# The last input tiles of a stage's first product, taken behind tiles of the next products

**Profile.** The page is one execution under the profiler, slowest core; times in us unless marked ns, Lnnn a source line. Parts: engine busy times, 40 slices in busy tenths (PEclk is TensorE's granted clock), DMA queues, the critical chain, the costliest instruction groups (busy, mean ns, idle before and its releaser), DMA issues.

```text
span 381.7 us, 8961 instructions; the slowest of 8 cores (372.9 to 381.7 us)
## 1 busy us (share of the span) xinstructions
PE 358.5 (94%) x3138; PEld 338.8 (89%) x3138; DVE 290.9 (76%) x748; ACT 215.9 (57%) x482; POOL 164.2 (43%) x353
## 2 busy tenths in 40 slices
PE   5999997999999999989999999799999999989981
PEld 5998386988999999979999999799999999979980
DVE  1477898464998898889895888363998898888862
ACT  2334631675666556678885553174666566678730
POOL 1176957064763243334513555252773444430011
PEclk9869996999999999999999999899999999989996
DMA  7999999577999999999997999678999999995002
GB/s 175 329 302 346 331 316 273 158 218 249 277 297 302 313 305 302 307 293 349 338 331 242 307 329 328 229 222 287 300 314 307 316 310 319 310 322 206 3 2 58
DMA packets 30956, 103.27 MB, mean 271 GB/s; under 512 B 4576, under 2 KB 6240, under 8 KB 30816
## 3 DMA queue, kind: packets, MB, share of 16 engines
q1 hardware_dynamic: 28736, 100.56, 82.9%
q10 hardware_dynamic: 2176, 2.15, 2.3%
HBM read 101.85 MB, written 0.84 MB: 269 GB/s over the span
## 4 chain that ended last, share of the span: by engine, by line
PE 74%; POOL 9%; issue 5%; DVE 4%; ACT 4%; DMA 2%; DVEq 0%; SPq 0%; POOLq 0%; ACTq 0%
PE psum L408 35%; PE psum L428 25%; PE psum L437 12%; DMA x_all<-x_in 2%; POOL conv L817 2%; PE psum L458 2%; ACT tap L608 1%; POOL sumsq L866 1%; DVE w_lo L1162 1%; POOL hv L883 1%; POOL tap_sum L817 1%; POOL hidden L891 1%; POOL a_in L828 1%; POOL hv L881 1%; DVE conv_out L1122 0%
## 5 line engine op out<-in xcount | busy, mean ns | idle before, releaser
L408 PE MATMUL psum<-xg,ring 128*128 128x138 f32 (+3 forms) x1024 | 140.1, 292 | 3.5 <-DMA ring<-slabs 1.9
L408 PEld LDWEIGHTS psum<-xg,ring 128*128 128x128 f32 x1024 | 130.6, 195 | 5.0 <-DMA ring<-slabs 2.1
L1162 DVE SCALAR_TENSOR_TENSOR w_lo<-ring,w_hi 128x1024 f16<-128x1024 f32 x104 | 130.0, 1269 | 0.0
L651 ACT ACTIVATE w_hi<-ring 128x1024 fp32r<-128x1024 f32 x104 | 107.5, 1047 | 4.9 <-PE psum L428 2.7
L428 PE MATMUL psum<-x_split,w_hi 128*128 128x272 f32 (+1 forms) x480 | 75.5, 299 | 0.0
L428 PEld LDWEIGHTS psum<-x_split,w_hi 128*128 128x128 f32 x480 | 63.7, 188 | 0.1
L428 PE MATMUL psum<-hidden,w_hi 128*128 128x272 f32 (+1 forms) x352 | 59.8, 307 | 2.7 <-POOL hidden L891 2.7
L881 POOL TENSOR_TENSOR result<-silu,factor 128x104 f32<-128x104 f32 (+1 forms) x44 | 19.2, 436 | 78.3 <-ACT silu L740 70.7
L428 PEld LDWEIGHTS psum<-hidden,w_hi 128*128 128x128 f32 x352 | 48.5, 193 | 3.5 <-POOL hidden L891 3.5
L437 PE MATMUL psum<-x,w_lo 128*128 128x136 f16 (+1 forms) x480 | 39.0, 223 | 0.0
L687 ACT ACTIVATE conv_out<-conv_in,const 128x136 f32<-128x136 f32 (+1 forms) x52 | 20.9, 401 | 32.0 <-DVE conv_in L1114 30.6
(11 more groups left out here) (110 smaller groups left out, 450.3 us busy)
## 6 DMA issues: line engine op xcount, KB each, us to landing
ring<-slabs SPq DMA_DIRECT2D x188, 512.0 KB, 6.8
mix_w<-mix ACTq DMA_DIRECT2D x1, 828.0 KB, 13.6
hv<-xv_in SPq DMA_DIRECT2D x1, 768.0 KB, 12.6
x_all<-x_in SPq DMA_DIRECT2D x4, 168.0 KB, 7.3
y<-xg SPq DMA_DIRECT2D x2, 201.0 KB, 3.8
ln_v_rows<-lnv ACTq DMA_DIRECT2D x1, 384.0 KB, 9.4
bias_s<-bs ACTq DMA_DIRECT2D x1, 276.0 KB, 15.0
const<-consts ACTq DMA_DIRECT2D x1, 258.0 KB, 7.1
```

Of the source, the lines that this page charges most:

```text
L408: last = nc.tensor.matmul(psum[:, bank(*key), 0:n], tile(FIRST_TILE[key] + k), rhs(k), start=k == 0, stop=k == ks - 1)
L651: nc.scalar.activation(w_hi[:, s % SPLIT_DEPTH, :], slab(n), ACT.Copy, scale=W_SCALE).then_inc(w_hi_ready, 1)
L1162: dve.scalar_tensor_tensor(w_lo[:, i, :], slab(SPLIT_SLABS[s]), W_SCALE, w_hi[:, i, :].bitcast(F32), ALU.mult, ALU.subtract).then_inc(w_lo ...
```

**Timings so far.**

| what | before |
|---|---|
| profiled execution: its own time / span of the slowest core | 383.58 us / 381.7 us |
| spans of the 8 cores | 372.9 to 381.7 us |
| granted TensorE clock, slowest core (mean) | 0.959; others 0.967 to 0.983 |
| busy PE, PEld | 358.5 us (94%), 338.8 us (89%) |
| busy DVE, ACT, POOL | 290.9 us (76%), 215.9 us (57%), 164.2 us (43%) |
| chain that ended last, by engine | PE 74%, POOL 9%, issue 5%, DVE 4%, ACT 4%, DMA 2% |
| DMA | 103.27 MB, mean 271 GB/s |

**Computes.**

```python
def rmsnorm(x, g):
    return x * lax.rsqrt(jnp.mean(x * x, axis=-1, keepdims=True) + EPS) * g

def mixer_c(h, past_c, w_in, conv_w, w_out):              # D_MODEL = 1024
    bg, cg, hx = jnp.split(h @ w_in, 3, axis=-1)
    hc, new_past_c = causal_dwconv(cg * hx, past_c, conv_w)
    return (bg * hc) @ w_out, new_past_c

def conv_ffn(h, past_f, w_up, conv_w, w_down):            # D_FF = 2816
    g, up = jnp.split(h @ w_up, 2, axis=-1)
    gc, new_past_f = causal_dwconv(g, past_f, conv_w)
    return (jax.nn.silu(gc) * up) @ w_down, new_past_f

for l in range(2):
    y = mixer(rmsnorm(x, norm_mix[l]))
    x = x + y
    y, _ = conv_ffn(rmsnorm(x, norm_ffn[l]), ...)
    x = x + y
```

**Patch.** Only TensorE's order of matmuls changes, and with it the points at which banks are asked for and semaphores raised. `product` can take a part of its tiles; `highs` and `lows` are the two halves of `split_product` for one slab. In each ConvFFN the last of the 8 tiles of `g` 0 is taken behind the highs of the first seven tiles of `up` 0. In the down products, tiles 20 and 21 of product 0 are taken behind tiles 0 to 9 of product 1. In `outc`, products 0, 1 and 2 first take 7 tiles each and then their last tile each. No other engine's program is changed.

```diff
-            def product(key, rhs, n, before=None):
-                bank_free(key)
+            def product(key, rhs, n, before=None, tiles=None):
                 ks = K_TILES[key[0]]
-                for k in range(ks):
+                tiles = tiles or range(ks)
+                if tiles[0] == 0:
+                    bank_free(key)
+                for k in tiles:
                     slab_ready(FIRST_TILE[key] + k)
                     if before:
                         before(k)
                     last = nc.tensor.matmul(psum[:, bank(*key), 0:n], tile(FIRST_TILE[key] + k), rhs(k),
                                             start=k == 0, stop=k == ks - 1)
-                last.then_inc(tile_done, 1)
+                if tiles[-1] == ks - 1:
+                    last.then_inc(tile_done, 1)
+
+            def highs(key, both, tiles, ready=None, used=1):
+                ks, first, o = K_TILES[key[0]], FIRST_TILE[key], begin(*key)
+                if tiles[0] == 0:
+                    bank_free(key)
+                n = (first + tiles[0]) // 8
+                pe.wait_ge(w_hi_ready, SPLIT[n] + 1)
+                for k in tiles:
+                    at = (first + k) % 8 * P
+                    if ready:
+                        ready(k)
+                    high = nc.tensor.matmul(psum[:, bank(*key), 0:2 * (T - o)], w_hi[:, SPLIT[n] % SPLIT_DEPTH, at:at + P],
+                                            both[:, k, :, o:T], start=k == 0, stop=k == ks - 1)
+                if used:
+                    high.then_inc(w_hi_used, used)
+
+            def lows(key, half, tiles, ready=None):
+                first, o = FIRST_TILE[key], begin(*key)
+                n = (first + tiles[0]) // 8
+                pe.wait_ge(w_lo_ready, SPLIT[n] + 1)
+                for k in tiles:
+                    at = (first + k) % 8 * P
+                    if ready:
+                        ready(k)
+                    low = nc.tensor.matmul(psum[:, bank(*key), 0:T - o], w_lo[:, SPLIT[n] % SPLIT_DEPTH, at:at + P],
+                                           half[:, k, o:T], start=False, stop=False, skip_group_check=True)
+                if tiles[-1] == K_TILES[key[0]] - 1:
+                    low.then_inc(tile_done, 1)
...
             def ffn(l):
                 norm = 2 * l + 1
-                for j in range(FF):
-                    product(("g", l, j), main(NORM_AT[norm]), T - NORM_AT[norm],
-                            (lambda k: pe.wait_ge(xg_ready, KD * norm + k + 1)) if j == 0 else None)
+                gate, up = ("g", l, 0), ("up", l, 0)
+                gained = lambda k: pe.wait_ge(xg_ready, KD * norm + k + 1)
+                split_there, half_there = x_there(norm)
+                product(gate, main(NORM_AT[norm]), T - NORM_AT[norm], gained, range(KD - 1))
+                highs(up, x_split, range(KD - 1), split_there, used=0)
+                product(gate, main(NORM_AT[norm]), T - NORM_AT[norm], gained, range(KD - 1, KD))
+                highs(up, x_split, range(KD - 1, KD), split_there)
+                lows(up, x16, range(KD), half_there)
+                rms(norm, frames(NORM_AT[norm]))
+                for j in range(1, FF):
+                    product(("g", l, j), main(NORM_AT[norm]), T - NORM_AT[norm])
                     if j == 1:
                         spread("rms%d" % norm)
-                    split_product(("up", l, j), x_split, x16, *(x_there(norm) if j == 0 else ()))
-                    if j == 0:
-                        rms(norm, frames(NORM_AT[norm]))
-                for m in range(KD):
-                    split_product(("down", l, m), hidden, hidden16,
-                                  *(hidden_there(l) if m == 0 else ()))
+                    split_product(("up", l, j), x_split, x16)
+
+                first, second = ("down", l, 0), ("down", l, 1)
+                hidden_split, hidden_half = hidden_there(l)
+                for tiles in (range(0, 8), range(8, 16)):
+                    highs(first, hidden, tiles, hidden_split)
+                    lows(first, hidden16, tiles, hidden_half)
+                early, late, other = range(16, FF - 2), range(FF - 2, FF), range(0, 24 - FF)
+                highs(first, hidden, early, hidden_split, used=0)
+                lows(first, hidden16, early, hidden_half)
+                for tiles in (other, range(other.stop, other.stop + 8)):
+                    highs(second, hidden, tiles, used=0)
+                    lows(second, hidden16, tiles)
+                highs(first, hidden, late, hidden_split, used=2)
+                lows(first, hidden16, late, hidden_half)
+                at = other.stop + 8
+                while at < FF:
+                    tiles = range(at, min(at + 8, FF))
+                    highs(second, hidden, tiles, used=int(len(tiles) == 8))
+                    lows(second, hidden16, tiles)
+                    at = tiles.stop
+                for m in range(2, KD):
+                    split_product(("down", l, m), hidden, hidden16)
...
-            for m in range(KD):
-                product(("outc", m), lambda k: hv[:, k, NORM_AT[3]:T], T - NORM_AT[3],
-                        (lambda k: pe.wait_ge(result_ready, UNIT_C + k + 1)) if m == 0 else None)
+            for tiles in (range(KD - 1), range(KD - 1, KD)):
+                for m in range(3):
+                    product(("outc", m), lambda k: hv[:, k, NORM_AT[3]:T], T - NORM_AT[3],
+                            (lambda k: pe.wait_ge(result_ready, UNIT_C + k + 1)) if m == 0 else None, tiles)
+            for m in range(3, KD):
+                product(("outc", m), lambda k: hv[:, k, NORM_AT[3]:T], T - NORM_AT[3])
```

**Effect.** The edit saved 1.4% of the run time.

The changed kernel took 375.68 us in the median of 4 runs, against 384.09 us of the kernel before in the same number (374.93 and 379.41 at the lowest). The ratio to the kernel before is 0.9864, 95% interval 0.9818 to 0.991: faster, by less than 2% over the whole interval. Beside the experiments it was timed again: ratio 0.9814, interval 0.9777 to 0.9851. The two intervals overlap; the two ratios stand for 5 and 7 us.

The account below looks back on a forecast made before the run. The prediction took TensorE to bound the kernel in every stage touched. It summed 2.4 + 2.5 + 0.3 = 5.2 us of stops and counted 1.5 us more for the clock, giving 376.0 us, range 372.3 to 379.8.

Parts of the forecast that it names:

- The outc term: At outc, TensorE's 2.5 us wait for its last input would be filled by passes of products 1 and 2: 2.5 us.
- The down term: At the two down stages, 2.4 of the 2.7 us of waits for the last two hidden tiles would come back.
- The gate term: At the first gate product, 0.3 us would come back from a TensorE wait of 0.4 us.
- The clock term: Clock falls behind the outc and second down stops, costing 1.7 and 1.2 us, might go too; half counted, 1.5 us.
- The feared side: Both down stages: w_lo and later w_hi release stop TensorE again, clock falls, about 385 us; slower by over 2%: 0.02.

**Why the prediction came out right in its time, and which steps were off.**

**The cause of the measured outcome** is that three stops of TensorE, at outc and in the two down stages, were filled with matmuls that had to run anyway. TensorE bounds these stages, so that time came back whole. Measured between fixed matmuls of TensorE, without any fall of its clock, the stretch with outc went from 57.6 to 54.9 us, that with the layer-0 down products from 113.25 to 111.85 and that with the layer-1 ones from 108.85 to 107.6, 5.4 us on each of eight cores. The rest came from the granted clock, which no longer fell behind these stops: 3.3 us on the slowest core. With outc's order alone the kernel took 0.989 of its time, with the down products' alone 0.9893, and each had its own share of these gains and not the other's. The full change took 0.9864, and 0.9814 in a second session: 5 and 7 us.

**The outc term, 2.5 us, was right, and a little small.** The gain was 2.7 us. A stop costs more than the idle time shown: the matmuls of outc start 0.114 us apart but last 0.278 us each in the profile, so across a stop the overlap of two neighbours, 0.16 us, is lost as well. The two cores whose clock didn't fall there had been idle for 2.44 and 2.56 us, and they gained 2.7 and 2.8 us. The Trainium skill's page "TensorE: Matmul & The Clock Gate", section "Step-by-step: what each phase is for", says the same in general: the drain of one matmul overlaps the fill of the next. The trace agrees, with 0.114 us from start to start of matmuls that last 0.278 us.

**The down term, 2.4 of 2.7 us, was near in size (the gain was 2.65 us), by errors that cancel, which is luck.** The prediction checked that `w_lo` (the float16 remainder of a weight slab, made by VectorE) would be there in time for the slab next in turn; it was, and for the one behind it too. But it looked no further: TensorE was now 1.3 us ahead, and the third slab, which VectorE makes only after it has read the first down product, came late. Two new stops of 0.20 and 0.37 us took the waits from 2.7 to 0.6 us, not to the 0.3 forecast. Against that, idle time understates these stops as well. Taken from start to start of the matmuls around them, less the usual spacing, the four old stops cost 3.5 us on a core whose clock did not fall, and the matmul behind each pair of them held up the next by 0.1 us; the two new stops cost 0.9 us. The new order also has one more turn from highs to lows and back in each stage, at an estimated 0.09 us from the spacings (behind such a turn the second high starts 0.21 us after the first, elsewhere 0.125 us). That makes 3.5 + 0.2 - 0.9 - 0.2 = 2.6 us of the 2.65 measured. When VectorE made the third slab before the read, both new stops went and the two stretches shrank by 0.37 and 0.52 us.

**The gate term, 0.3 us, failed.** The step was to count the wait of 0.4 us ahead of the last tile of the first gate product as time that high matmuls of the `up` product could use. Six of the seven could, but the one of tile 6, put in front too, waits for GpSimd's half of that tile's split, which is as late. With this part of the change alone TensorE took 5.32 us from the first gate matmul to the first statistics matmul of layer 0, where it had taken 5.25 us: 0.07 us lost.

**The clock term, 1.5 us as half of what the falls cost, rested on the right mechanism with too low a share.** The slowest core lost 1.7 us behind outc and 1.6 us behind the layer-1 down stop, and all of it came back. The prediction read 1.7 and 1.2; the 1.2 came from a stretch of 3 us in which the clock was at 0.61, but the 3 us ahead of it were at 0.82 already. Cores that were held at 0.81 through the whole first ConvFFN left out, the clock fell behind the outc stop on 15 of 22 profiled cores where the stop was there, and behind a down stop in 8 of 44 cases; where the stops had been taken away or filled with matmuls whose result nobody reads, it never did, in 36 and 72 cases. Filling the stops with matmuls whose result nobody reads, and changing nothing else, brought the clock back but not the stop: outc's remaining 114 matmuls took 13.28 us in place of 14.95, the three stretches were as long as before without a fall, and the kernel took 0.998 of its time (interval 0.9952 to 1.0007). The same page of the Trainium skill, section "What's actually happening", says that a monitor gates the array's clock by how busy TensorE has recently been, in a cycle that isn't tied to the kernel's start; the trace agrees as far as it goes, with falls behind the same outc stop on 6 of 8 cores of one execution and none on the other 2.

**Why a correct 3.3 us of falls isn't simply added.** On the profiled executions the sum closes: the slowest core of before spent 283.0 us in the three stretches and that of after 274.3, 8.7 us less, 5.4 of stops and 3.3 of falls; 0.9 us went the other way ahead of them, 0.2 us more came at the end, and the span fell by 8.0. But the time is that of the slowest of eight cores, and which one that is depends also on falls ahead of anything the change touches: between 15 and 67 us the granted clock was 0.87 on the slowest core of before, and between 15 and 59 us 1.00 on two cores of after, and the first ConvFFN's first statistics matmul starts anywhere from 81.3 to 90.2 us. By how often the falls came, their mean cost was 15/22 of 1.7 us and 8/44 of 1.6 us twice, 1.7 us a core; with the 5.4 us that makes 7.1. The prediction's 6.7 us below its starting point of 382.7 sits there, partly by luck: half of what it had read as the falls' cost happened to be near that mean. The first session's ratio says less, 5.2 us, from three executions of the changed kernel.

**The feared side showed by half.** The prediction's strongest way to a slower kernel was that `w_lo` and the later release of `w_hi` would stop TensorE again in both down stages, and that the clock would fall behind the new stops. The stops for `w_lo` did come, 0.6 us in all, though from VectorE's order and not from its rate, as they went when one slab was made earlier. The clock fell behind none of them, in 44 cases. No stop for `w_hi` and none for a weight transfer appeared in these stages, and the stretch behind outc isn't longer for outc's head start (108.8 to 108.9 us with outc's order alone, as before).

**What to carry to other kernels.**

Read a stop of the bounding engine as idle time, plus the overlap of two neighbouring instructions, plus what the clock does behind it; and look for the last in several cores, since one core shows one draw. Before moving work into a stop, follow the inputs of that work too, and two or three pieces beyond it: the head start reaches the next producer's queue, and there a mere order of instructions can give some of it back. To tell what a stop costs from what the clock costs, fill it with matmuls that nobody reads, and measure the distance between two fixed instructions on that engine rather than the whole span.

**What the runs showed of the hardware that wasn't expected.**

- Distances between fixed matmuls with the same stops agree to 0.15 us over eight cores and several kernels (to 0.35 us where outc's stop, 2.2 to 2.7 us long, lies between them), and the falls of the clock add steps of nearly one size: 1.6 us behind the down stops of either layer, 1.7 us behind outc's.
- A stop of 1.1 to 1.2 us, right behind one of 0.3 us or less, was at times enough for the granted clock to go down to the lower level (1.2 GHz of 2.4) for a while (8 of 44); one of 2.2 to 2.7 us did so more often than not (15 of 22). With stops of 0.6 us or less at these places it wasn't seen in 108 cases.
- Matmuls whose result is thrown away kept the clock up as the useful ones did: in the filled kernel the outc wait left was 0.4 to 0.6 us and the clock stayed at 1.00 behind it on every core.
